# Router logits with stationary router weights in four column groups, and two tiles' h2 rows on ScalarE and GpSimd

## The edit

- The logits of a tile are made in two products. `logit_part` holds router weights (32 columns, of which 20 count) stationary and streams the 128 turned columns past them; two of the eight blocks of 128 rows add up in each of four groups of 32 columns. ScalarE copies the result out, and `logit` multiplies it with a 0/1 matrix, which adds the four groups and turns it back to tokens by logits.
- For tiles 0 and 1 the h2 rows are scaled by ScalarE (`scale_row`) and multiplied and shifted by GpSimd. VectorE keeps tiles 2 and 3, and makes tile 2 ahead of the last `add_x`.

```diff
+            def logit_part(t):
+                name = f"part{t}"
+                wait_bank(pe, name)
+                wait_emptied(pe, f"x1T{t}.1")
+                for i in range(2):
+                    for g in range(4):
+                        a = 20 * (t // TPR * KD + 2 * g + i)
+                        mm = pe.matmul(bank(name)[g * QUAD:(g + 1) * QUAD, 0:P], scaled_flat[:, a:a + QUAD],
+                                       h2T[:, t % 2, 2 * g + i, :], start=(i == 0), stop=(i == 1))
+                mm.then_inc(psum_full, 1)
             def logit(t):
-                product(name, bank(name, 20), lambda k: h2T[:, t % 2, k, :],
-                        lambda k: scaled_w[:, t // TPR, k, :], KD)
+                wait_bank(pe, f"logit{t}")
+                wait_emptied(pe, f"part{t}")
+                pe.matmul(bank(f"logit{t}", 20), logit_parts[:, t % 2, :], const("sel"), start=True, stop=True
+                          ).then_inc(psum_full, 1)
...
             pe.wait_ge(scaled_ready, 1)
+            wait_emptied(pe, "shift_all")
+            logit_part(0)
+            last_quarter(3)
+            logit_part(1)
             logit(0)
-            last_quarter(3)
             turn_x1(2, 0)
             turn_x1(2, 1)
             logit(1)
+            logit_part(2)
             turn_x1(3, 0)
             turn_x1(3, 1)
             logit(2)
+            logit_part(3)
             logit(3)
...
-            for t in range(TT):
-                x1_square(t)
-                empty_x1(t, 0)
-                empty_x1(t, 1)
+            def empty_part(t):
+                wait_full(act, f"part{t}")
...
+                act.activation(logit_parts[:, t % 2, :], bank(f"part{t}", P), ACT.Copy).then_inc(act_emptied, 1)
+            def scale_row(t):
+                act.wait_ge(rstd_ready, t + 1)
+                act.activation(h2[:, t, :], xbuf[:, t, :], ACT.Copy, scale=small[:, 40 + t:41 + t]).then_inc(h2_turn, 1)
+            x1_square(0)
+            empty_x1(0, 0)
+            empty_x1(0, 1)
+            x1_square(1)
+            wait_full(act, "wo1.1")
+            scale_row(0)
+            empty_x1(1, 0)
+            empty_x1(1, 1)
+            empty_part(0)
+            scale_row(1)
+            x1_square(2)
+            empty_part(1)
+            empty_x1(2, 0)
+            empty_x1(2, 1)
+            empty_part(2)
+            x1_square(3)
+            empty_x1(3, 0)
+            empty_x1(3, 1)
+            empty_part(3)
...
             add_x(0)
             add_x(1)
             rstd(0)
-            h2_rows_out(0)
             add_x(2)
             rstd(1)
-            h2_rows_out(1)
-            logit_out(0)
-            add_x(3)
             rstd(2)
             h2_rows_out(2)
+            add_x(3)
+            logit_out(0)
             logit_out(1)
             rstd(3)
             h2_rows_out(3)
...
+            for t in range(2):
+                r = t // TPR
+                pool.wait_ge(norm2_landed, 16 * 2 * REQS)
+                pool.wait_ge(h2_turn, t + 1)
+                pool.tensor_tensor(h2[:, t, :], h2[:, t, :], scale2[:, r, :], ALU.mult).then_inc(h2_scaled, 1)
+                pool.wait_ge(h2_scaled, t + 1)
+                pool.tensor_tensor(h2[:, t, :], h2[:, t, :], shift2[:, r, :], ALU.add).then_inc(h2_pool, 1)
```

More of the change, by code:

```diff
@@ L76 @@
 EARLY = {"ident": (0, 128), "maskL": (128, 256), "maskU": (256, 256), "cos": (512, 256),
-         "sin": (768, 256), "perm": (1024, 128), "pick": (1152, 2), "one": (1154, 1), "sum": (1155, 128)}
-EARLY_W = 1283
+         "sin": (768, 256), "perm": (1024, 128), "pick": (1152, 2), "one": (1154, 1), "sum": (1155, 128),
+         "sel": (1283, 20)}
+EARLY_W = 1303
 LATE = {"tri": (0, 128), "ones": (128, 128), "iota": (256, 128), "iota4": (384, 4), "tokid": (388, 4),
@@ L373, in hybrid_layer @@
         scaled_w = mvf[:, 128:448].rearrange("p (r k n) -> p r k n", r=REQS, k=KD)
+        scaled_flat = mvf[:, 128:128 + 20 * (2 * KD - 1) + QUAD]
         shift_all = mvf[:, 448:488].rearrange("p (r n) -> p r n", r=REQS)
@@ L382, in hybrid_layer @@
         h2T = hmf.rearrange("p (b k t) -> p b k t", b=2, k=KD)
+        logit_parts = inout[:, 3328:3328 + 2 * P].rearrange("p (b t) -> p b t", b=2)
         hTf = inout[:, :]
@@ L490, in hybrid_layer @@
         h2_dve = sem("h2_dve")
+        h2_turn = sem("h2_turn")
+        h2_scaled = sem("h2_scaled")
+        h2_pool = sem("h2_pool")
         scaled_ready = sem("scaled_ready")
@@ L771, in store_h2 @@
                 sp.dma_start(h2_rows[t * P:(t + 1) * P, :], h2[:, t, :]).then_inc(h2_stored, 16)
-            for t in range(TT):
-                sp.wait_ge(h2_dve, t + 1)
-                store_h2(t)
+            sp.wait_ge(h2_pool, 1)
+            store_h2(0)
+            sp.wait_ge(h2_dve, 1)
+            store_h2(2)
+            sp.wait_ge(h2_pool, 2)
+            store_h2(1)
+            sp.wait_ge(h2_dve, 2)
+            store_h2(3)
             wait_full(sp, "wo3.1")
@@ L1159, in turn_x1, with logit @@
                 transposes(f"x1T{t}.{h}", [xbuf[:, t, (4 * h + n) * P:(4 * h + n + 1) * P] for n in range(4)])
-            def logit(t):
-                name = f"logit{t}"
+            def logit_part(t):
+                name = f"part{t}"
                 wait_bank(pe, name)
                 wait_emptied(pe, f"x1T{t}.1")
-                product(name, bank(name, 20), lambda k: h2T[:, t % 2, k, :],
-                        lambda k: scaled_w[:, t // TPR, k, :], KD)
+                for i in range(2):
[4 more added lines that the diff above has]
+                mm.then_inc(psum_full, 1)
+            def logit(t):
+                wait_bank(pe, f"logit{t}")
+                wait_emptied(pe, f"part{t}")
+                pe.matmul(bank(f"logit{t}", 20), logit_parts[:, t % 2, :], const("sel"), start=True, stop=True
+                          ).then_inc(psum_full, 1)
             pe.wait_ge(merged_ready, 8)
@@ L1514, in empty_x1 @@
                 if t >= 2:
-                    wait_full(act, f"logit{t - 2}")
+                    wait_full(act, f"part{t - 2}")
                 act.activation(h2T[:, t % 2, 4 * h:4 * h + 4, :],
@@ L1518, in empty_x1 @@
                                ACT.Copy).then_inc(act_emptied, 1)
-            for t in range(TT):
-                x1_square(t)
-                empty_x1(t, 0)
-                empty_x1(t, 1)
+            def empty_part(t):
+                wait_full(act, f"part{t}")
+                if t >= 2:
+                    wait_full(act, f"logit{t - 2}")
+                act.activation(logit_parts[:, t % 2, :], bank(f"part{t}", P), ACT.Copy).then_inc(act_emptied, 1)
[21 more added lines that the diff above has]
+            empty_part(3)
             def high_half(n, place, slot, h, nth=None):
@@ L1563, in store_row @@
                 act.dma_start(y_rows[bass.ds(tile * P, P), :], ybuf[:, q, :]).then_inc(y_stored[q], 16)
-            act.wait_ge(h2_dve, TT)
+            act.wait_ge(h2_dve, 2)
+            act.wait_ge(h2_pool, 2)
             for h in range(2):
@@ L2477, in shape_constants @@
     put(EARLY, early, "sum", total)
+    sel = np.zeros((P, 20), f)
+    for n in range(20):
+        sel[n::QUAD, n] = 1.0
+    put(EARLY, early, "sel", sel)
     put(LATE, late, "tri", (i[:, None] < i[None, :]).astype(f))
```

## The computation

```python
x = x + g1 * (merged @ w_out)
h2 = rms_norm(x, norm2_g) * (1 + sc2) + sh2
x = x + g2 * hier_moe(h2, ...)
# in hier_moe, t = the rows of h2:
g_logits = t @ rg_w + rg_b                  # 4 groups
e_logits = t @ re_w + re_b                  # 16 experts
grp = argmax(g_logits); top_v, top_i = top_k(e_logits of that group, 2)
out = sum of the two chosen experts' silu(t @ w_gate) * (t @ w_up) @ w_down, weighted
```

## Baseline

| what | value |
|---|---|
| measured time | 775.98 us |
| span of the profiled execution | 775.8 us |
| TensorE busy | 709.9 us (92%) |
| VectorE busy | 518.1 us (67%) |
| ScalarE busy | 401.4 us (52%) |
| GpSimd busy | 172.3 us (22%) |
| TensorE, 402.5 to 419.8 us | 16.39 of 17.30 us busy |
| TensorE, 419.8 to 426.9 us | 7.10 of 7.10 us busy |

### Profiler output for the unedited kernel

How to read it: one execution, slowest core, us unless ns; L and a number is a source line. 1 busy time by engine, 2 the same in 40 slices (tenths; PEclk the granted TensorE clock), 3 DMA queues, 4 the chain that set the end, 5 groups by cost and what they waited for, 6 DMA issues and landing times.

```text
span 775.8 us, 9948 instructions
## 1 busy us (share of the span) xinstructions
PE 709.9 (92%) x3694; PEld 564.7 (73%) x3694; DVE 518.1 (67%) x655; ACT 401.4 (52%) x488; POOL 172.3 (22%) x107
## 2 busy tenths in 40 slices
PE   3889999999999999999999899999999999999800
PEld 3567677777888788888888577888888888888600
DVE  2635653802545445887128799999999999999537
ACT  4432225223645636323225278777777777777323
POOL 0003233333223132359640100000011000000040
PEclk9999999999999999999998799999999999999965
DMA  9992677758415522575803599999999999994163
GB/s 314 298 284 75 183 235 241 244 161 233 123 28 207 146 82 70 202 221 201 325 0 123 187 419 378 374 405 389 393 410 393 395 405 388 388 392 168 74 230 122
DMA packets 79615, 192.22 MB, mean 248 GB/s; under 512 B 14350, under 2 KB 55574, under 8 KB 73436
## 3 DMA queue, kind: packets, MB, share of 16 engines
q1 hardware_dynamic: 72196, 169.86, 62.1%
q0 software_dynamic: 4272, 11.31, 4.0%
q10 hardware_dynamic: 3112, 10.59, 3.4%
HBM read 179.10 MB, written 16.83 MB: 253 GB/s over the span
## 4 chain that ended last, share of the span: by engine, by line
PE 67%; DVE 11%; issue 10%; ACT 5%; SPq 4%; DMA 2%; POOLq 0%; POOL 0%; DVEq 0%; ACTq 0%
PE psum L819 53%; PE psum L903 2%; ACT xbuf L1443 2%; SPq L671 2%; ACT xbuf L1451 2%; PE psum L1224 2%; PE psum L936 2%; SPq L638 2%; PE psum L1077 1%; DVE moe_low L2241 1%; PE psum L889 1%; DVE xbuf L1874 1%; DVE stat L1879 1%; DMA slot<-ada_w 1%; PE psum L1100 1%
## 5 line engine op out<-in xcount | busy, mean ns | idle before, releaser
L2354 POOL TENSOR_TENSOR low_ring<-front_ring,high_ring 128x1024 fp32r<-128x1024 f32 x49 | 119.4, 2440 | 262.1 <-ACT high_ring L1348 262.1
L1348 ACT ACTIVATE high_ring<-front_ring 128x1024 fp32r<-128x1024 f32 x51 | 53.9, 1056 | 172.7 <-PE psum L819 121.0
L2241 DVE TENSOR_TENSOR moe_low<-front_ring,half_high 128x2048 fp32r<-128x2048 f32 x48 | 109.3, 2290 | 12.5 <-ACT half_high L1532 12.2
L819 PE MATMUL psum<-h_low,high_ring 128*128 128x512 f32 x288 | 107.2, 390 | 0.0
L819 PE MATMUL psum<-half_high,xsT_low 128*128 128x512 f32 x256 | 102.1, 399 | 2.7 <-DVE moe_low L2241 1.4
L819 PE MATMUL psum<-half_high,xsT_high 128*128 128x512 f32 x256 | 100.3, 392 | 0.0
L819 PE MATMUL psum<-moe_low,xsT_high 128*128 128x512 f32 x256 | 100.2, 391 | 0.0
L1532 ACT ACTIVATE half_high<-front_ring 128x2048 fp32r<-128x2048 f32 x48 | 91.7, 1916 | 12.0 <-PE psum L819 9.8
L819 PE MATMUL psum<-h_high,low_ring 128*128 128x512 f32 x224 | 91.2, 407 | 1.2 <-DVE low_ring L1742 1.2
L819 PE MATMUL psum<-h_high,high_ring 128*128 128x512 f32 x224 | 87.4, 390 | 0.0
L2241 DVE TENSOR_TENSOR moe_low<-slots,half_high 128x2048 fp32r<-128x2048 f32 x32 | 73.1, 2287 | 1.0 <-ACT half_high L1532 0.9
(11 more groups left out here) (314 smaller groups left out, 1277.4 us busy)
## 6 DMA issues: line engine op xcount, KB each, us to landing
front_ring<-w_down SPq DMA_DIRECT2D x16, 2048.0 KB, 10.6
front_ring<-w_in SPq DMA_DIRECT2D x34, 512.0 KB, 6.1
xbuf<-ada_w SPq DMA_DIRECT2D x32, 512.0 KB, 4.4
slot<-w_gate SPq DMA_DIRECT2D x8, 2048.0 KB, 10.4
front_ring<-w_up SPq DMA_DIRECT2D x8, 2048.0 KB, 10.4
slots<-w_up SPq DMA_DIRECT2D x8, 2048.0 KB, 10.8
slots<-w_gate SPq DMA_DIRECT2D x8, 2048.0 KB, 10.2
y_rows<-inout ACTq DMA_DIRECT2D x16, 512.0 KB, 10.6
```

Of the source, the lines that this page charges most:

```text
L819: mm = pe.matmul(out, lhs(a, k), rhs(b, k), start=(start and k == 0 and a == 1), stop=(stop and k == count - 1 and (a, b) == (0, 0)))
L1348: act.activation(dst, src.rearrange("p (k n) -> p k n", k=KD), ACT.Copy).then_inc(high_ready, 1)
L2241: dve.tensor_tensor(low_of(slot, h), half_of(slot, h), half_high[place].bitcast(F32), ALU.subtract).then_inc(low_dve, 1)
L2354: pool.tensor_tensor(low, src, high.bitcast(F32), ALU.subtract).then_inc(low_ready, 1)
```

## Timing with the edit

The edit cost 0.54% of the run time.

The changed kernel takes 779.77 us (median of 8 runs, 777.64 to 781.24); the kernel before took 775.67 us beside it. The ratio is 1.0054, 95% interval 1.0039 to 1.0069: slower by 4.1 us, where 774.3 us had been predicted.

A forecast was written before the change was run, and what follows sets the result against it. The prediction took a chain through VectorE, TensorE and ScalarE to the choice of experts as the bound. A last add 0.9 us later and shorter logits put the last logit 1.8 us earlier: 774.3 us, range 772.6 to 776.5.

The forecast's parts named there:

- The prediction's sum: Chain from last residual add to last logit: add ends near 420.5 us, last logit about 425.1 instead of 426.85 us.
- its one sentence on the slower side: VectorE waits longer for the square, a GpSimd pass slows it, last add 3 us late: 777.8 us; slower had chance 0.13.
- the last residual add ending 17.9 us after the first one starts: On VectorE: the last residual add ends near 420.5 us, 0.9 us later than before, after about 3 us idle.
- the last logit done 22.5 us after that start: End of the logit chain: last logit at about 425.1 us instead of 426.85 us, 1.8 us earlier.
- VectorE's wait for the square of tile 2: Before tile 2's h2 row, VectorE idles about 3 us for ScalarE's square, which stands behind two scalings of 1.06 us each.
- One tile's products in four column groups: New logits on TensorE: 16 records of 128 columns run side by side, 0.55 us at full clock, 1.1 us at half.
- The 386 ns: Time given to one of the kernel's own 256-column TensorE products alone, against 68 ns each in four groups.
- carried almost whole to the end: Gathers and expert loads wait on the logit chain, so its 1.8 us gain reaches the end almost whole.

## Looking back

### Why the prediction was wrong

**The main cause.** The change lost 4.1 us (779.77 against 775.67 us) because GpSimd's four passes over the h2 rows of two tiles held up VectorE, which was on the path that sets the end: the chain of work that ended last passes through the three operations that were held, a residual add and the two of tile 2's h2 row. Each has two SBUF inputs and waited for a running pass; they lasted 2.57, 2.58 and 3.25 us in place of 0.69, 1.28 and 1.23 us, 5.2 us in all. With the passes left out and nothing else changed they were short again, the choice of experts started 5.19 us earlier after the first residual add, and the kernel took 773.5 us. With GpSimd kept busy about as long by clears (9.9 us, for 10.65 us of passes), which write SBUF but read nothing, it took 773.54 us. Each measured against the kernel before beside it, the passes cost about 6.1 us in the whole time; the 0.9 us beyond 5.2 lies within the intervals of the two ratios.

The Trainium skill, page "SBUF — State Buffer", section "Who interferes with whom", says that a VectorE instruction with two SBUF inputs contends with a GpSimd instruction that reads SBUF, and not with one that only writes it. The same page of the Trainium skill says in its section "Summary: rules for kernel authors" that in this case the second of the two to issue blocks until the first finishes. The traces here agree: VectorE was held up by the multiplying and adding passes and not by the clears, and each held operation had begun during a pass and ended 0.55 to 1.08 us after it.

**The step that failed.** The prediction's sum let VectorE's operations keep the durations they had in the kernel before, while GpSimd worked beside them. It put a GpSimd pass slowing VectorE into its one sentence on the slower side, together with longer waits for the square, at 3 us and 777.8 us. The term belonged in the sum at 5.2 us. Even the 777.8 us doesn't follow from that sum: with the last add 3 us later than before and the 2.7 us that the sum gains behind it, the time would be 776.3 us.

**What held.** The other totals of the sum came out, one of them partly by luck. It had the last residual add ending 17.9 us after the first one starts (420.5 less 402.58): without the passes this was 17.89 us, with them 23.07 us. It had the last logit done 22.5 us after that start: without the passes 22.66 us, in the changed kernel 27.85 us. VectorE's wait for the square of tile 2, put at about 3 us, was 2.65 us, but not as reasoned: the square was to stand behind two scalings of 1.06 us, and only one (1.15 us) fell into the wait. ScalarE had made the other, of 1.14 us from 411.10 us, while VectorE was still adding, and could start the second only after the reciprocal at 415.34 us. VectorE also waited 0.71 us for TensorE in tile 2's add, which no term of the sum holds. So the 17.9 us owes part of its closeness to misses that offset each other. One tile's products in four column groups, put at 0.55 us at full clock and 1.1 us at half, took 0.64 us at a granted clock of 1.00 and 1.08 us at 0.50. (The 386 ns that the prediction gives to a product alone is the mean of records that ran side by side; the estimate doesn't need it.) That the gain or loss at the choice of experts is carried almost whole to the end held too: 3.58 us later there was 4.1 us at the end, and in the four kernels timed with a part of the change left out or replaced the two differed by less than 0.4 us.

**The sign of the two halves.** The new logits alone took 773.55 us, 1.9 us faster than the kernel before, close to the 1.7 us that the prediction gave to the whole. The h2 rows on ScalarE and GpSimd alone took 782.12 us, 6.7 us slower. The prediction had them delay the last residual add by 0.9 us; in the changed kernel it came 6.0 us later after the first.

**Without the hold, too, the offload brought nothing.** With the passes left out, VectorE still doesn't make two of the four rows, which cost it about 5 us, and the time (773.5 us) is that of the new logits with all rows on VectorE (773.55 us). Up to the last add the room was given back: 2.65 us of waiting for the square of tile 2, 0.71 us of waiting for TensorE in tile 2's add, and 2.5 us for the row of tile 2, which now stands ahead of it, so that the last add ended 1.01 us later. Behind it that row is gone, but a wait of 1.12 us for the last square took part of the gain back. This was measured for this order of the rows alone.

### What to carry to other kernels

Before work goes from VectorE to GpSimd, look at which VectorE operations will run beside it: if they take two operands from SBUF and GpSimd's pass reads SBUF, each may wait for the pass to end, and that belongs in the sum as soon as VectorE is on the path. Here the hold was no idle time in the trace: it lay inside the operation's own duration, so compare the durations of equal operations (2.57 and 0.69 us). Two halves of a change that act on the same stretch are worth timing apart: here one gained 1.9 us and the other lost 6.7 us. An engine that is relieved gains only up to its next wait, so find that wait first.

### What the runs showed of the hardware

Being held up looks like waiting and not like sharing of speed: an operation of 0.69 us lasted 2.57 us, and the three ended 0.55, 1.08 and 1.08 us after the pass, 0.14 to 0.20 us less than each takes alone, so nearly all of their work came behind it. It seems to go both ways: GpSimd's second passes, which began with 0.47 and 1.00 us of a VectorE operation left, lasted 2.71 and 3.20 us, the first ones 2.38 and 2.36 us. The second passes add where the first multiply, and none was timed without VectorE beside it, but the two differ by 0.49 us, about as the remainders do. Clears of 128x1024 on GpSimd, 0.95 us for one, cost VectorE nothing that the trace shows.
